# Attention scores of two heads as 64-row products, with the q and gate projections spread between the V units

**Profile.** How to read it: one execution, slowest core, us unless ns; L and a number is a source line. 1 busy time by engine, 2 the same in 40 slices (tenths; PEclk the granted TensorE clock), 3 DMA queues, 4 the chain that set the end, 5 groups by cost and what they waited for, 6 DMA issues and landing times.

```text
span 984.0 us, 17149 instructions; the slowest of 8 cores (977.7 to 984.0 us)
## 1 busy us (share of the span) xinstructions
PE 948.3 (96%) x6995; PEld 850.9 (86%) x6995; DVE 613.1 (62%) x857; ACT 478.4 (49%) x752; POOL 85.0 (9%) x97
## 2 busy tenths in 40 slices
PE   8999999999999999987999999999999899999997
PEld 6999999999999999976979999999998566655674
DVE  5554334443434435777868888885644677798995
ACT  5232223222221223574666667763212766778875
POOL 0110011100110011301100111111200000000000
PEclk9999999999999999998999999999999899999999
DMA  7332332243223212639353234332433996799994
GB/s 236 94 100 86 115 100 71 65 123 99 85 65 102 104 53 61 180 108 302 111 170 95 88 109 118 110 121 74 89 81 97 329 299 187 208 325 319 333 328 164
DMA packets 40982, 145.25 MB, mean 148 GB/s; under 512 B 5156, under 2 KB 5428, under 8 KB 40648
## 3 DMA queue, kind: packets, MB, share of 16 engines
q1 hardware_dynamic: 39332, 140.26, 46.3%
q0 software_dynamic: 1328, 3.64, 1.5%
q10 hardware_dynamic: 244, 0.26, 0.1%
HBM read 141.96 MB, written 2.17 MB: 146 GB/s over the span
## 4 chain that ended last, share of the span: by engine, by line
PE 73%; DVE 11%; ACT 5%; issue 5%; DMA 5%; SPq 0%; DVEq 0%; ACTq 0%
PE ps L1446 54%; PE ps L1474 12%; DVE cvt L1298 3%; DVE wl L1197 3%; PE ps L1425 2%; ACT wh L894 2%; DMA raw<-w 2%; DMA rawx<-w 2%; PE ps L1632 1%; DMA h<-x 1%; DVE xp L1147 1%; PE ps L1656 1%; PE ps L1587 1%; ACT cvt L977 1%; DVE xdd L1309 0%
## 5 line engine op out<-in xcount | busy, mean ns | idle before, releaser
L1446 PE MATMUL ps<-xh,wh 128*128 128x264 f32 (+1 forms) x1360 | 281.4, 288 | 4.2 <-DVE xl L1203 2.2
L1446 PE MATMUL ps<-xl,wh 128*128 128x264 f32 (+1 forms) x1360 | 277.7, 285 | 0.0
L1446 PE MATMUL ps<-xh,wl 128*128 128x264 f32 (+1 forms) x1360 | 277.5, 285 | 0.0
L1197 DVE TENSOR_TENSOR wl<-raw,wh 128x1024 fp32r<-128x1024 f32 (+2 forms) x183 | 223.4, 1230 | 80.2 <-ACT wh L894 78.5
L894 ACT ACTIVATE wh<-raw 128x1024 fp32r<-128x1024 f32 (+2 forms) x183 | 182.0, 1005 | 137.0 <-PE ps L1446 118.7
L1446 PEld LDWEIGHTS ps<-xh,wh 128*128 128x128 f32 (+1 forms) x1360 | 211.6, 188 | 7.1 <-issue 2.0
L1446 PEld LDWEIGHTS ps<-xl,wh 128*128 128x128 f32 (+1 forms) x1360 | 211.0, 188 | 0.0
L1446 PEld LDWEIGHTS ps<-xh,wl 128*128 128x128 f32 (+1 forms) x1360 | 210.5, 188 | 0.0
L1197 DVE TENSOR_TENSOR wl<-rawx,wh 128x1024 fp32r<-128x1024 f32 x80 | 96.2, 1222 | 17.8 <-ACT wh L894 16.5
L894 ACT ACTIVATE wh<-rawx 128x1024 fp32r<-128x1024 f32 x80 | 83.2, 1055 | 19.9 <-DMA rawx<-w 13.7
L1298 DVE SCALAR_TENSOR_TENSOR cvt<-xp,par_s,cvt 128x528 f32<-128x528 f32 (+1 forms) x96 | 69.3, 722 | 13.7 <-ACT cvt L977 11.4
(11 more groups left out here) (263 smaller groups left out, 1247.6 us busy)
## 6 DMA issues: line engine op xcount, KB each, us to landing
raw<-w SPq DMA_DIRECT2D x151, 512.0 KB, 4.4
rawx<-w SPq DMA_DIRECT2D x80, 512.0 KB, 9.4
raw<-w SPq DMA_DIRECT2D x24, 384.0 KB, 3.1
vt<-vadd SPq DMA_DIRECT2D x1, 2560.0 KB, 21.9
kT<-kadd SPq DMA_DIRECT2D x1, 2368.0 KB, 13.1
h<-x SPq DMA_DIRECT2D x4, 528.0 KB, 11.1
raw<-w SPq DMA_DIRECT2D x8, 256.0 KB, 2.6
sini_s<-sini POOLq DMA_DIRECT2D x8, 128.0 KB, 2.4
```

Source lines behind the costliest of these rows:

```text
L1197: dve.tensor_tensor(wl[:, t % SLOTS, 0:n], src, wh[:, t % SLOTS, 0:n].bitcast(F32), ALU.subtract).then_inc(rest_dve, 1)
L1446: ins = pe.matmul(bank(pair(i) + a, HALF, mrows), w[:, s, k * P:k * P + mrows], x[:, k, a * HALF:(a + 1) * HALF], start=k == 0 and w is wh ...
```

**Old kernel.**

| | before |
|---|---|
| median of 3 runs | 985.55 us (984.18 to 988.35) |
| profiled execution | 985.79 us |
| span of its slowest core | 984.0 us (cores 977.7 to 984.0) |
| TensorE matmul busy | 948.3 us (96%) |
| VectorE busy | 613.1 us (62%) |
| ScalarE busy | 478.4 us (49%) |
| GpSimd busy | 85.0 us (9%) |
| HBM, mean over the span | 146 GB/s |

**Computes.**

```python
q = q.reshape(b, L, ATTN_HEADS, ATTN_HEAD_DIM)            # 16 heads of 64
s = jnp.einsum('bqhd,bkhd->bhqk', qi, k) * scale
s = s + cqi[..., None] - ckh[:, :, None, :]
s = jnp.where(k_pos[None, :] <= pi[:, None], s, -jnp.inf)
p = jax.nn.softmax(s, axis=-1)
o = jnp.einsum('bhqk,bkhd->bqhd', p, v)
...
merged = (jax.nn.sigmoid(g_ssm) * (o_ssm @ lw['w_br_ssm'])
          + jax.nn.sigmoid(g_attn) * (o_attn @ lw['w_br_attn']))
```

**Modification.** Three things change. The scores of heads 2u and 2u+1 are given together, each a product over its own 64 rows (partitions 0 to 63 and 64 to 127), alternating between the halves, in pieces of 256, 256 and 80 keys, into two pairs of PSUM banks; `qz` holds q without zeros. The 24 tiles of q and the gates are put three by three before each V unit, and read the features where they lie, without a copy. In the first groups of the state-space projections the columns of norms, the turned stack (`rows4`, `rows5`) and the first C convolution move later in the order, `rows3` slightly, and the second C tiles move from group 2 to group 1. The v output leaves in three transfers instead of two.

```diff
+OWN_TILES = [(kind, c, i) for kind in ("q", "ga", "gs") for c in range(HALVES) for i in range(KT * WIDE // SLOT)]
+OWN_PER_V = len(OWN_TILES) // KT
+V_AND_OWN = [tile for m in range(KT) for tile in OWN_TILES[m * OWN_PER_V:(m + 1) * OWN_PER_V] + [("V", m, 0)]]
...
-            before_evac("B", 0, [("rs", 1), ("evac", AT["dtf", 0]), ("cols",)])
-            steps.extend(conv_steps("B", 0))
-            unit("C", 0, [("Cturn", 0)] + conv_steps("C", 0) + [("rows1",)], {0: [("rows0",)]})
+            before_evac("B", 0, [("rs", 1), ("evac", AT["dtf", 0])])
+            unit("C", 0, [("rows1",)], {0: [("cols",)] + conv_steps("B", 0), 1: [("rows0",)]})
         else:
-            steps.extend(conv_steps("B", g, some(g - 2, ("S", g - 2))) + [("Cturn", g)] + some(g - 2, ("Sown", g - 2)) + conv_steps("C", g)
-                         + [("rows4",), ("rows5",)] * (g == 1))
-        unit("x", (g, 0), conv_steps("x", (g, 0), some(g - 1, ("T", g - 1, 0), ("T", g - 1, 1))) + some(g - 2, ("Y", g - 2)) + some(g - 3, ("YT", g - 3)))
+            steps.extend(conv_steps("B", g, some(g - 2, ("S", g - 2))) + [("Cturn", g)] + some(g - 2, ("Sown", g - 2)) + conv_steps("C", g))
+        unit("x", (g, 0), ([("Cturn", 0)] + conv_steps("C", 0) if g == 0 else []) + [("rows4",), ("rows5",)] * (g == 1)
+             + conv_steps("x", (g, 0), some(g - 1, ("T", g - 1, 0), ("T", g - 1, 1))) + some(g - 2, ("Y", g - 2)) + some(g - 3, ("YT", g - 3)))
...
-    for m in range(KT):
-        unit("V", m, [("vt", m - 1)] if m else [])
-    unit("q", 0, (), {0: [("vt", KT - 1)]})
-    unit("q", 1, (), {0: [("qt", 0)]})
-    unit("ga", 0, (), {0: [("qt", 1)]})
-
-    fill = [(kind, c, j) for kind, c in (("ga", 1), ("gs", 0), ("gs", 1), ("bs", 0), ("bs", 1)) for j in range(len(UNITS[AT[kind, c]].nks))]
+    for kind, n, j in V_AND_OWN:
+        i = AT[kind, n]
+        splits(UNITS[i].tiles[j] + 1 + AHEAD)
+        steps.append(("unit", i, j))
+        if j == len(UNITS[i].nks) - 1:
+            steps.append(("evac", i))
+        if kind == "V":
+            steps.extend([("vt", n - 1)] * (n > 0) + [("qt", n - 1)] * (n in (1, 2)))
+
+    fill = [("bs", c, j) for c in range(HALVES) for j in range(len(UNITS[AT["bs", c]].nks))]
+    fill_at = [i for i in range(HEADS + 2) if i not in (HEADS - 2, HEADS - 1)]
...
-                    for a in range(2):
-                        pairs = qz[HD * a:HD * a + HD, 8 * c:8 * c + 8, :].rearrange("p (u a) t -> p u a t", a=2)
-                        ins = act.activation(pairs[:, :, a, :], turned(6 + c, HD, HD * a), ACT.Copy)
-                    ins.then_inc(qz_ready, 1)
+                    act.wait_ge(y_given, GROUPS)
+                    act.activation(qz[:, 4 * c:4 * c + 4, :], turned(6 + c), ACT.Copy).then_inc(qz_ready, 1)
...
-                elif kind == "score":
+                elif kind == "score" and step[1] % 2 == 0:
...
-                    for b, c0, c1 in ((4, 0, BANK), (5, BANK, KEYS)):
-                        pe.matmul(bank(b, c1 - c0, OWN), qz[:, i, :], kT[:, i // 2, c0:c1], start=True, stop=False)
-                        ins = pe.matmul(bank(b, c1 - c0, OWN), pick[:, i:i + 1].to_broadcast([P, OWN]), ckrows[:, c0:c1], start=False, stop=True)
-                    ins.then_inc(score_given, 1)
+                    for c0, c1 in ((0, BANK // 2), (BANK // 2, BANK), (BANK, KEYS)):
+                        for a in range(2):
+                            rows = slice(HD * a, HD * a + HD)
+                            pe.matmul(bank(score_bank(a), c1 - c0, OWN, at=c0), qz[rows, i // 2, :], kT[rows, i // 2, c0:c1], start=c0 in (0, BANK), stop=False)
+                    for a in range(2):
+                        for c0, c1 in ((0, BANK), (BANK, KEYS)):
+                            ins = pe.matmul(bank(score_bank(a), c1 - c0, OWN, at=c0), pick[:, i + a:i + a + 1].to_broadcast([P, OWN]), ckrows[:, c0:c1],
+                                            start=False, stop=True)
+                        ins.then_inc(score_given, 1)
```

More of the change, by code:

```diff
@@ L63 @@
 VROWS = [128, 128, 128, 128, STREAM - 512]
+VFIRST = PRE - META
+VOUT = [(0, 64, 3, VFIRST - 384), (64, 512 - VFIRST, 3, VFIRST - 320), (512 - VFIRST, META + OWN, 4, 0)]
 CWIN = OWN + HIST + 1
@@ L81 @@
 AHEAD = 3
-C1_GROUP = 2
+C1_GROUP = 1
 SUMMED = (KT - 2, KT)
@@ L144, in list_units @@
         add("x", (g, 0))
+        add("z", g, width=GW)
+        add("x", (g, 1))
         if g == C1_GROUP:
             add("C", 1, width=WIDE)
-        add("z", g, width=GW)
-        add("x", (g, 1))
     for m in range(KT):
         add("K", m)
-    for m in range(KT):
[L152 to L155, removed]
+    per = SLOT // WIDE
+    nks, at, base = (per,) * (KT // per), {}, len(tiles)
+    for t, (kind, n, i) in enumerate(V_AND_OWN):
+        width = P if kind == "V" else WIDE
+        at.setdefault((kind, n), []).append(base + t)
+        tiles.append((kind, n, i, KT if kind == "V" else per, width))
+    for (kind, n), of in sorted(at.items(), key=lambda u: (u[0][0] != "V", u[1][0])):
+        units.append(Unit(kind, n, of, (KT,) if kind == "V" else nks, P if kind == "V" else WIDE, EMPTIED_BY[kind]))
+    for c in range(HALVES):
+        add("bs", c, 2 * KT, WIDE)
     for kind in ("ba", "wo"):
@@ L169 @@
 OWN_FIRST = AT["q", 0]
-TAIL = UNITS[OWN_FIRST].first
+LATE_FIRST = AT["bs", 0]
+TAIL = UNITS[LATE_FIRST].first
 def slot_of(t):
@@ L321, in make_schedule @@
         if g == 0:
-            before_evac("B", 0, [("rs", 1), ("evac", AT["dtf", 0]), ("cols",)])
-            steps.extend(conv_steps("B", 0))
-            unit("C", 0, [("Cturn", 0)] + conv_steps("C", 0) + [("rows1",)], {0: [("rows0",)]})
-        else:
-            steps.extend(conv_steps("B", g, some(g - 2, ("S", g - 2))) + [("Cturn", g)] + some(g - 2, ("Sown", g - 2)) + conv_steps("C", g)
-                         + [("rows4",), ("rows5",)] * (g == 1))
-        unit("x", (g, 0), conv_steps("x", (g, 0), some(g - 1, ("T", g - 1, 0), ("T", g - 1, 1))) + some(g - 2, ("Y", g - 2)) + some(g - 3, ("YT", g - 3)))
+            before_evac("B", 0, [("rs", 1), ("evac", AT["dtf", 0])])
+            unit("C", 0, [("rows1",)], {0: [("cols",)] + conv_steps("B", 0), 1: [("rows0",)]})
+        else:
+            steps.extend(conv_steps("B", g, some(g - 2, ("S", g - 2))) + [("Cturn", g)] + some(g - 2, ("Sown", g - 2)) + conv_steps("C", g))
+        unit("x", (g, 0), ([("Cturn", 0)] + conv_steps("C", 0) if g == 0 else []) + [("rows4",), ("rows5",)] * (g == 1)
+             + conv_steps("x", (g, 0), some(g - 1, ("T", g - 1, 0), ("T", g - 1, 1))) + some(g - 2, ("Y", g - 2)) + some(g - 3, ("YT", g - 3)))
+        unit("z", g, some(g - 1, ("T", g - 1, 2), ("T", g - 1, 3)) + some(g - 2, ("Yr", g - 2)) + [("rows2",)] * (g == 0))
+        made = conv_steps("x", (g, 1), [("rows3",)] * (g == 0))
+        unit("x", (g, 1), made[:2] + some(g - 1, ("T", g - 1, 4), ("L", g - 1)) + made[2:] + some(g - 1, ("Lm", g - 1)) + some(g - 2, ("Yn", g - 2)))
         if g == C1_GROUP:
             unit("C", 1)
[L331 to L334, removed]
     b = GROUPS - 1
@@ L365, in make_schedule @@
     for i in range(HEADS + 2):
-        filled = fill[i * len(fill) // (HEADS + 2):(i + 1) * len(fill) // (HEADS + 2)]
+        filled = [fill[fill_at.index(i)]] if i in fill_at else []
         if i < HEADS:
-            steps.extend([("score", i)] + [("turn", i - 1)] * (i > 0) + [("exp", i)])
+            steps.extend([("score", i)] + [("vt", KT - 1)] * (i == 0) + [("turn", i - 1)] * (i > 0) + [("exp", i)])
             give(i - 2)
             fill_in(filled, [("scale", i)])
+            if not filled:
+                steps.append(("scale", i))
         elif i == HEADS:
@@ L474, in build_program @@
             sqj = sb("sqj", [P, WIDE], F32, s)
-        with ExitStack() as s:
-            sb("past_z", [P, 6 * GW], F32, s)
-            vx = sb("vx", [P, 2, STREAM], F32, s)
         sb("past_ssd", [P, 19 * GW + 5 * P])
@@ L497, in build_program @@
         with ExitStack() as s:
-            qz = sb("qz", [P, HEADS, OWN], F32, s)
+            qz = sb("qz", [P, KT, OWN], F32, s)
             pr = sb("pr", [P, 2, KEYS], F32, s)
@@ L502, in build_program @@
             otok = sb("otok", [P, D], F32, s)
-            xoh = sb("xoh", [P, KT, OWN], F32R, s)
-            xol = sb("xol", [P, KT, OWN], F32R, s)
         with ExitStack() as s:
@@ L531, in build_program @@
                 cs = sb("cs", [48, KEYS], F32, e)
+            with ExitStack() as e:
+                sb("past_steps", [P, 6 * STREAM], F32, e)
+                vx = sb("vx", [P, 2, STREAM], F32, e)
             with ExitStack() as e:
@@ L570, in turned_pair @@
         def turned_pair(m):
-            return 4 + 2 * (m % 2)
+            return 6 if m == KT - 1 else 4
         def sum_bank(n):
@@ L609, in build_program @@
         yt_turned, os_hi, os_ready = sem("yt_turned"), sem("os_hi"), sem("os_ready")
-        mask_in, qz_clear, xo_ready = sem("mask_in"), sem("qz_clear"), sem("xo_ready")
```

(66 more changed lines are left out.)

**Outcome.** Run time went up by 0.94%.

The changed kernel took 994.76 us (median of 4 runs, 993.77 to 995.53) against 985.21 us: a ratio of 1.0094, 95% interval 1.0072 to 1.0116. It is slower by 9.5 us, not faster. On the chip on which the experiments ran, some executions show single cores or a die at a lower granted clock, so the times given there are medians of the executions in which every core had over 0.975, while the ratios and intervals beside them take in more executions and are wider. These are the page of the changed kernel's slowest core (core 5): its span, its busy shares, the span in 40 slices.

A forecast was written before the change was run, and what follows sets the result against it. TensorE was taken to bound the kernel almost throughout, DMA only the tail. The terms -3.5 - 5.5 + 1.5 - 7 + 5 summed to -9.5 us, so about 976 us, range 967 to 984.

The forecast's parts named there:

- The first projections: Near 450 us: turning the stack one unit later puts 5.9 us of products into a 6.7 us wait; 3.5 us saved.
- DMA takes over only in the tail: Whole kernel: TensorE bounds it almost throughout, and DMA bounds only the tail, at a share near 1.00.
- The V stage: q and gate tiles between V units only move; about 5.5 us at the old q stage go, about 1.5 us return.
- the old waits around q: Start of the old q stage: 3.5 us of waiting and the slow clock behind it, together about 5.5 us, go.
- the new end: End of the V stage: the first scores now follow V directly and pay about 1.5 us back.
- The packed scores: Attention: if both array halves work at once, a pair of heads saves about 0.9 us, eight pairs 7 us.
- What attention gives back: Attention: less filler per head, the 2.8 us loop, and two heads without filler give back about 5 us.
- The tail: From the attention branch on: weight buffers full at its start, then paced by transfers; moves earlier, keeps its length.
- the five terms: Whole sum: first projections -3.5, old q stage -5.5, first scores +1.5, packed scores -7, attention giving back +5 us.
- The named way to end slower: Halves do not overlap (+7 us) and four weight buffers starve tiles between V units (+8): 991 us; slower given 0.07.

**Why the prediction was wrong.**

**The main cause.** The change was forecast to save 9.5 us and cost 9.5. The main cause is the new order of the first state-space projections: with that order alone put back the kernel took 987.4 us, 2.8 us over the kernel before instead of 9.5. Most of these 6.7 us are the place of the four short weight tiles of the second C half. In group 1 they leave 5.6 us of products in the buffers just as 4.9 MB of cached K and V go through the same transfer queue. With the four tiles back in group 2 the kernel took 988.7 us, 5.4 us less of the loss; with the tiles left where they are and the load of K and V moved two groups on it took 988.3 us, 5.8 us less. The second cause is two waits at the ends of the V stage. A new order without them, each V unit ahead of its three tiles, took 986.1 us. That is 8.1 us less, but it isn't the old order put back, so it measures what the stage could give and not what it lost against the kernel before.

**The first projections: forecast 3.5 us saved; this step failed.** The reasoning was that TensorE waits 6.7 us for the stack that VectorE builds, and that one unit of products (5.9 us) put into the wait fills it. The wait did go, and the forecast left 2.4 of the 5.9 us for later waits. But the turned x tiles need ScalarE's copies of the turned stack, and the change put these right ahead of them where a whole unit had lain between: TensorE waits 8.85 us there, more than the 6.7 us that went. The granted clock is 0.51 from 460 to 470 us, no gain on the 0.50 to 0.71 that two cores of the kernel before show from 450 to 460 us. That alone made the stage about 1.3 us longer: the whole order put back gave 987.4 us, the C tiles alone put back 988.7. The move of the C tiles, part of the change, has no term in the sum at all: it was put at nothing, without asking what else the queue carries at that time, and it cost 5.4 us. The window of 450 to 460 us on which the 6.7 us wait was read also had DMA at a share of 1.03, against the forecast's statement that DMA takes over only in the tail: the load of K and V ran there, in part while TensorE stood still anyway. Products put into a wait help only if the next consumer of the same chain isn't moved up against it.

**The V stage: forecast 4 us saved; failed too.** The tiles do flow between the V units with no wait, as forecast (10.6 us for each group, DMA at 0.64), and four buffers are enough there. The ends were missed. At the start TensorE stands still for 3.07 us ahead of the first q tile and then runs at a clock of 0.83 between 700 and 720 us. No record names what released it; in the program q's first unit waits there for the last group of the state-space branch to leave the PSUM banks that it will use. At the far end the first scores wait 4.03 us for the last V unit (1.82 to 4.56 us over the eight cores). The forecast counted the old waits around q as removed and gave the new end 1.5 us. With each V unit ahead of its three tiles both waits went, and the kernel took 986.1 us, 8.1 us less of the loss. Against the kernel before the stage cost 0.6 us on one core and 6.9 us on another, since in the kernel before the waits around q were 3.5 us on the first, with a clock of 0.83 behind them, and 1.0 and 1.1 us on the second, at a clock of 1.00. Which core is slowest differs between the kernels, so the slowest core's 5.5 us of old waits weren't what every core had to gain.

**The packed scores: forecast 7 us saved; right in mechanism, somewhat over-sized.** With full-row scores put back the kernel took 999.8 us, 5 to 6 us more; a pair's fp32 products take 1.16 us in halves and 1.95 us over all rows, 0.79 us saved, and the period falls by 0.68 us. The forecast had 0.9 us a pair. A perfect overlap would take half of 1.95 us, 0.98 us. Each fp32 product stands in the records as two instructions (12 for six products), so neighbours lie in the same half every second time; whether the missing 0.18 us is due to that was not measured. The Trainium skill (TensorE: Matmul & The Clock Gate, Part 3: Packing small matmuls — row/col tiling) says that matmuls on distinct row groups of the array run concurrently, and that matmuls start and end strictly in program order. This trace agrees with the first, 1.16 us instead of 1.95; it can't show the order of the ends, which are modelled in the profile.

**What attention gives back: forecast 5 us; about right in size.** From the first scores to the last product the kernel took 182.4 and 182.2 us, against 181.9 and 182.4 us of before with the 12 moved tiles taken out. So the gain of the packed scores, 5.4 us, is eaten there. About 4.2 us of it can be read: with full rows a pair of heads without its filler takes 7.64 - 2.78 = 4.86 us, where the kernel before, with more filler, took 8.76 - 4.17 = 4.59 us, which is 2.2 us over eight pairs; the first pair, at a lower clock (0.91 from 800 to 820 us), takes 0.5 us more than the next ones; and the last heads, which have no filler, wait 1.48 us.

**The tail: forecast to keep its length; right.** From the first product of the attention branch to the last of all it took 121.5 us before and 121.2 us after on core 5.

**The sum.** Three of the five terms failed, the one of the first projections and the two of the V stage. They came from reading one wait and its filler, not what the moved work meets at its new place. The named way to end slower was not the one that happened: the halves do overlap, and the four buffers do not starve the tiles between V units; transfers come late only at the end of that stage. With the old order of the first projections, each V unit ahead of its three tiles, and the packed scores and spread tiles kept, the kernel took 980.9 us, 3.8 us under the kernel before (978.3 to 981.4 us against 983.7 to 985.5; the wider interval of the ratio reaches 1.0004). So much was there to gain, less than half of the forecast.

**What to carry to other kernels.**

Before work is moved in an order that every engine walks, ask at its new place what the transfer queue carries there and how many microseconds of products lie in the buffers; four buffers of short tiles when a large load starts cost 5.4 us here, while longer tiles at the same load cost no such wait. A filled wait may only move on to the next consumer of the same chain. When a stage is interleaved, try the long unit first: here its emptying and the wait of the first short tile were then covered, at both ends, for 8.1 us.

**What the runs showed of the hardware.**

Fp32 products on the two halves of the array's rows, given alternately, took 1.16 us where the same two heads took 1.95 us over all rows, which is 0.79 of the 0.98 us that a perfect overlap would save. The granted clock fell behind standing still: to 0.83 in the 20 us around a wait of 3.07 us, and to 0.51 in the 10 us that hold the end of the 8.85 us wait; 1.00 is the 2.4 GHz level and 0.51 is nearly all at the 1.2 GHz one. The same wait need not cost the same clock: in the kernel with K and V loaded later every core waits 2.69 us between 479 and 486 us, and from 480 to 490 us six cores show 1.00, core 4 0.83 and core 7 0.86. The same transfers cost cores differently: in the changed kernel the second wait for weights near 490 us was 1.20 us on core 4 and 5.66 us on core 6, though all eight run the same order.
